# Mixer stages of a two-layer encoder as steps between dense matmuls, with x kept in DRAM

## The diff under test

The mixers become generators (`mix_even`, `mix_odd`), one per engine, that yield after every step; the dense stage calls `next(mix)` at fixed places between its matmuls (`steps_at`, by unit and slot: a token unit has 12 slots, one per half token tile, a feature unit two). All engines take the same steps in the same order.

- The even order is now bqk, lowrank, bv, aq, ak, bg, av, outb, outa. 97 steps stand from bv to outa: 17 gate steps in bv and aq, 14 state steps in ak, 25 value steps in ak and bg, 7 turn steps in av, 30 attention rounds and 4 turns in av, outb and outa. `out0` becomes two times 8 units over half of the rows: outb (gated half, runs while attention goes on) and outa. Heads are the outer loop of the attention rounds.
- The odd order is cq, gates, ck, then cv and co mixed; 60 steps stand from ck to out1. `gate_biases` with its memsets is the first of them, at ck0.
- Banks: dense features use 2 pairs instead of 3 (gu and down still 3), tokens 4 banks instead of 6, the steps the other four; scores, values and turned differences have one buffer where two stood.
- `x` is written to DRAM by ACT's queue before the first and third norm, its place serves as scratch space, and POOL's queue brings it back before `outb0` and `out1` add to it.
- Modulation parts: 24 (not 32) stand in the even projections, from bqk2 to aq3, loaded after the norm has read x; 56 (not 48) stand in the first feed-forward. The gains of the mixers' norms are columns now, applied as a scale when turned tiles are copied; silu and sigmoid are applied when bg and co are taken from PSUM. POOL's products go. The distance band is made before the first norm.

The diff, cut to its core:

```diff
+            for name, count, kind, ks in (("bqk", 4, "feature", KD), ("lowrank", 1, "narrow", KD), ("bv", 2, "token", KD),
+                  ("aq", 4, "feature", KD), ("ak", 4, "feature", KD), ("bg", 2, "token", KD),
+                  ("av", 2, "token", KD), ("outb", KD, "feature", KD // 2), ("outa", KD, "feature", KD // 2)):
+            u.pair = u.n % (3 if base in ("gu", "down") else 2)
+            u.banks = [(tokens + m) % 4 for m in range(TILES)]
-        ATT_ITERS = [(t, h) for t in range(TILES) for h in range(A_HEADS)]
+        ATT_ITERS = [(t, h) for h in range(A_HEADS) for t in range(TILES)]
+        EARLY = 6 * MOD_PARTS
+        for name, n, count in (("bqk0", 2, 2), ("bqk0", 3, 3), ("lowrank0", 0, 3), ("bv0", 0, 4), ("bv0", 1, 4),
+                               ("aq0", 0, 2), ("aq0", 1, 2), ("aq0", 2, 2), ("aq0", 3, 2)):
+        for n in range(2):
+            place("bv0", n, (0, 2, 4, 6, 8, 10))
+        for n in range(4):
+            place("aq0", n, (0, 1) if n == 0 else (0,))
+        for n in range(4):
+            place("ak0", n, (0, 0, 1, 1) if n < 3 else (0, 0, 1))
+        for n in range(2):
+            place("bg0", n, range(12))
+        place("av0", 0, range(0, 10))
+        place("av0", 1, range(12))
+        for n in range(KD):
+            place("outb0", n, (0, 1))
+        place("outa0", 0, (0, 1, 2))
...
         def _(pool):
+            pool.wait_ge(x_spilled, 16)
+            pool.wait_ge(normed_ready, KD)
+            mod_loads(0, EARLY)
+            pool.wait_ge(ob_full, len(B_ITERS))
+            pool.dma_start(x[:].rearrange("p k t -> p (k t)"), x_kept).then_inc(x_back, 16)
+            pool.wait_ge(group_full, groups_before["gu00"])
+            mod_loads(EARLY, len(MOD_ORDER))
+            pool.wait_ge(x_spilled, 32)
+            pool.wait_ge(w_ready, TILES * len(STEPS))
+            pool.dma_start(x[:].rearrange("p k t -> p (k t)"), x_kept).then_inc(x_back, 16)
...
         def _(pe):
+            def mix_steps(u, slot, mix):
+                if mix is not None:
+                    for _ in range(steps_at.get((u.i, slot), 0)):
+                        next(mix)
             def feature_tile(u, operand, before=None, mix=None):
+                    if k + 1 == u.ks // 2:
+                        mix_steps(u, 0, mix)
                 last.then_inc(group_full, 1)
+                mix_steps(u, 1, mix)
+            def token_units(us, mix):
+                            if k + 1 == KD // 2:
+                                mix_steps(u, 2 * t, mix)
                         last.then_inc(group_full, 1)
+                        mix_steps(u, 2 * t + 1, mix)
+            def mix_even():
+                for c in range(5):
+                    if c:
+                        turn_kd(c - 1)
+                    yield
+                    if c == 4:
+                        break
+                    if c:
+                        pe.wait_ge(kd_taken, c)
+                    logits(c)
+                    yield
+                    yield
+                    yield
...
+                def a_scores(it):
+                    if it:
+                        pe.wait_ge(biased_ready, 2 * it)
...
+                for kind, j in ATT_PLAN:
+                        if j < n:
+                            a_scores(j)
+                        if 2 <= j < n + 2:
+                            turn_diff(j - 2)
+                        if 3 <= j < n + 3:
+                            a_values(j - 3)
+                    yield
...
+            feature_units("bqk0", after_norm(0))
+            narrow_unit("lowrank0", NARROW_E)
+            token_units(phase["bv0"], mix)
+            feature_units("aq0", mix=mix)
+            feature_units("ak0", mix=mix)
+            token_units(phase["bg0"], mix)
+            token_units(phase["av0"], mix)
+            feature_units("outb0", operand=turned(4), mix=mix)
+            feature_units("outa0", lambda k: pe.wait_ge(mix_lo, B_HEADS + k + 1), turned(0), mix)
...
         def _(act):
+            def spill():
+                act.dma_start(x_kept, x[:].rearrange("p k t -> p (k t)")).then_inc(x_spilled, 16)
+            def turned(n, dst, out, gain):
+                act.wait_ge(mix_full, n + 1)
+                for s in range(2):
+                    last = fn(seq(dst, s), out[s], ACT.Copy, scale=gain)
...
         def _(dve):
+            def gate_biases():
+                dve.wait_ge(late_loaded, LATE)
+                dve.wait_ge(x_spilled, 32)
+                dve.wait_ge(group_full, groups_before["gates1"] + 1)
+                v.memset(z_cv[:, :, :, C_V:C_V + 1].rearrange("p h t o -> p (h t o)"), 1.0)
                 for b in range(2):
+                    last = v.memset(diag[b][:], 0.0)
+                last.then_inc(diag_zero, 1)
                 link(v.memset(i_row[:], 0.0))
                 link(v.memset(lf_row[:], 0.0))
+                link(v.memset(m_row[:], 0.0))
```

More of the change, by code:

```diff
@@ L70, in plan_units, with add @@
     units, at = [], 0
[L72 removed]
+    def add(name, numbers, kind, ks=KD):
         nonlocal at
[L74 removed]
+        for n in numbers:
             slots = 2 if kind == "token" else 1
@@ L369, in build @@
         bank_user = {}
+        tokens = 0
         for u in units:
             base = u.name.rstrip("0123456789")
-            if base in ("out", "down", "gates"):
+            if base in ("out", "outa", "outb", "down", "gates"):
                 by = "dve"
@@ new lines, in build @@
+        place("av0", 0, range(0, 10))
[3 more added lines that the diff above has]
+        place("outa0", 0, (0, 1, 2))
+        even_steps = sum(c for (i, _), c in steps_at.items())
+        assert even_steps == N_GATE + N_STATE + N_VALUE + N_TURN + len(ATT_PLAN), (
+            even_steps, N_GATE, N_STATE, N_VALUE, N_TURN, len(ATT_PLAN))
+        ODD_PLAN = ["gates", "rows", "columns", "first"]
+        for n in range(len(STEPS)):
+            for t in range(TILES):
+                ODD_PLAN.append((n, t))
@@ new lines, in build @@
+        ODD_PLAN.insert(ODD_PLAN.index((5, 0)), ("finish", 0))
+        ODD_PLAN.append(("finish", 1))
+        ODD_PLAN += [("turn", 0), ("finish", 2), ("turn", 1), ("turn", 2), ("finish", 3), ("turn", 3)]
+        odd_units = phase["cv1"] + phase["co1"]
+        odd_units.sort(key=lambda u: u.i)
+        place("ck1", 0, (0,))
+        place("ck1", 1, (0,))
+        place("ck1", 3, (1,))
+        place("cv1", 0, (0,))
+        left = len(ODD_PLAN) - 4 - 7
+        for k, u in enumerate(odd_units[1:7]):
+            for slot in range(12):
+                if slot % 3 < 2 and left:
+                    steps_at[u.i, slot] = 1
+                    left -= 1
@@ L482, in rows @@
+        u = odd_units[7]
+        while left:
+            steps_at[u.i, 0] = steps_at.get((u.i, 0), 0) + 1
+            left -= 1
+        for slot in (1, 3, 5, 7, 9, 11):
+            steps_at[u.i, slot] = 1
+        place("out1", 0, (4,))
+        assert sum(c for (i, _), c in steps_at.items()) - even_steps == len(ODD_PLAN)
         def rows(weight):
@@ L1036, in _ @@
+            for g in range(FG):
+                feature_units(f"gu1{g}", after_norm(3) if g == 0 else None)
+                down_units(1, g)
             norm_sums(4)
@@ L1102, in take_low @@
                 for s in range(2):
-                    last = fn(seq(low, s), pair(0)[s][0:NARROW_E, :], ACT.Copy)
+                    last = fn(seq(low, s), pair(u.pair)[s][0:NARROW_E, :], ACT.Copy)
                 last.then_inc(free_act, 1)
@@ new lines, in _ @@
+            run(phase["ak0"][2:], take_features(after_mods(EARLY // MOD_PARTS, lambda n: z_a[:, 4 + n, :]), lambda n: 1.0), mix)
+            run(phase["bg0"], take_tokens(lambda n, t: z_bg[:, n, t, :], ACT.Silu), mix)
+            run(phase["av0"], take_tokens(lambda n, t: z_av[:, n, t, :]), mix)
+            run(phase["outb0"], take_nothing, mix)
+            run(phase["outa0"], squares_of(1), mix)
+            norm(1, 1)
+            feed_forward(0)
+            spill()
+            norm(2, 0)
@@ L1350, in _ @@
+            run(phase["out1"], squares_of(3), mix)
+            norm(3, 1)
+            feed_forward(1)
             norm(4, None)
```

1272 lines of the change are left out of this document (676 added, 596 removed).

## The computation

```
for i in range(2):
    sh1, sc1, g1, sh2, sc2, g2 = split(silu(c) @ w_mod[i] + b_mod[i], 6)
    h = rmsnorm(x, norm1_g[i]) * (1 + sc1) + sh1
    mix = even_mixer(h) if i == 0 else odd_mixer(h)
    x = x + g1 * mix
    h = rmsnorm(x, norm2_g[i]) * (1 + sc2) + sh2
    x = x + g2 * (silu(h @ w_g) * (h @ w_u)) @ w_down
return rmsnorm(x, final_g)
```

## Where the time went without the edit

| | |
|---|---|
| median of 3 runs (lowest, highest) | 2269.53 us (2260.77, 2273.3) |
| the profiled execution | 2271.29 us |
| its span, first to last instruction | 2269.5 us |
| mean granted TensorE clock | 0.93 |
| DMA | 162.40 MB, mean 72 GB/s |

### Its profile

One profiled execution on the slowest core, in us unless ns is written; L12 is line 12 of the kernel. 1 busy time (PEld: TensorE's weight loads), 2 busy tenths in 40 slices (PEclk: granted clock), 3 DMA queues, 4 the chain that ended last, 5 costly groups with the idle time before them and its releaser, 6 DMA issues.

```text
span 2269.5 us, 28625 instructions
## 1 busy us (share of the span) xinstructions
PE 2067.2 (91%) x12081; PEld 1771.2 (78%) x12081; DVE 988.2 (44%) x1852; ACT 594.0 (26%) x1070; POOL 97.1 (4%) x148
## 2 busy tenths in 40 slices
PE   7899976268989999999998899977889999999998
PEld 2789964156878888888887789945678888888887
DVE  1844448543366565563225411168543222222223
ACT  3312236511232111211123322254223211221123
POOL 2011000200000100000000000030000000000000
PEclk9899979555989999999998999988989999999999
DMA  7344310000124444442212111100012212222212
GB/s 267 94 132 140 103 38 1 19 1 1 56 58 138 130 130 121 126 125 65 66 54 58 39 56 56 59 17 1 28 47 66 65 56 66 65 63 59 66 54 77
DMA packets 209575, 162.40 MB, mean 72 GB/s; under 512 B 9964, under 2 KB 196424, under 8 KB 208424
## 3 DMA queue, kind: packets, MB, share of 16 engines
q1 hardware_dynamic: 197280, 117.67, 17.2%
q0 software_dynamic: 12016, 42.38, 6.1%
q10 hardware_dynamic: 152, 0.53, 0.1%
HBM read 157.40 MB, written 3.15 MB: 71 GB/s over the span
## 4 chain that ended last, share of the span: by engine, by line
PE 86%; DVE 8%; ACT 4%; issue 1%; DMA 1%; SPq 0%; ACTq 0%; DVEq 0%
PE bank L705 57%; PE bank L692 11%; PE bank L720 5%; PE bank L667 1%; PE bank L970 1%; PE bank L649 1%; PE bank L899 1%; PE bank L913 1%; PE bank L835 1%; PE bank L907 1%; PE bank L773 1%; DMA wide<-in_w_mod_dram 1%; PE bank L782 1%; PE bank L824 1%; DVE diff L1573 1%
## 5 line engine op out<-in xcount | busy, mean ns | idle before, releaser
L705 PE MATMUL bank<-h_hi,w_hi 128*128 128x256 f32 (+1 forms) x1792 | 459.6, 338 | 6.0 <-DVE lf_row L1678 4.8
L705 PE MATMUL bank<-h_hi,w_lo 128*128 128x256 f32 (+1 forms) x1792 | 458.1, 337 | 0.0
L1387 DVE TENSOR_TENSOR w_lo<-raw,w_hi 128x1024 fp32r<-128x1024 f32 (+2 forms) x187 | 238.0, 1276 | 503.7 <-ACT w_hi L1072 503.7
L705 PE MATMUL bank<-h_lo,w_hi 128*128 128x256 f32 (+1 forms) x1792 | 456.2, 336 | 0.0
L705 PEld LDWEIGHTS bank<-h_hi,w_hi 128*128 128x128 f32 x1792 | 337.0, 189 | 45.6 <-issue 6.5
L705 PEld LDWEIGHTS bank<-h_lo,w_hi 128*128 128x128 f32 x1792 | 338.3, 189 | 38.2
L705 PEld LDWEIGHTS bank<-h_hi,w_lo 128*128 128x128 f32 x1792 | 337.5, 188 | 37.3
L1072 ACT ACTIVATE w_hi<-raw 128x1024 fp32r<-128x1024 f32 (+3 forms) x188 | 204.3, 1090 | 235.8 <-DMA raw<-in_ffn_w_down_dram 128.3
L692 PE MATMUL bank<-w_hi,h_hi 128*128 128x256 f32 x672 | 192.1, 286 | 7.6 <-DVE w_lo L1387 7.6
L1406 DVE SCALAR_TENSOR_TENSOR mod_acc<-mod_raw,c_cols,mod_acc 128x512 f32<-128x512 f32 x280 | 191.3, 746 | 14.7 <-DMA mod_raw<-in_w_mod_dram 14.7
L692 PE MATMUL bank<-w_lo,h_hi 128*128 128x256 f32 x672 | 191.5, 285 | 0.0
(11 more groups left out here) (238 smaller groups left out, 2048.1 us busy)
## 6 DMA issues: line engine op xcount, KB each, us to landing
raw<-in_ffn_w_gu_dram SPq DMA_DIRECT2D x176, 256.0 KB, 3.4
mod_raw<-in_w_mod_dram POOLq DMA_DIRECT2D x80, 512.0 KB, 4.3
raw<-in_ffn_w_down_dram SPq DMA_DIRECT2D x64, 256.0 KB, 3.2
wide<-in_w_mod_dram SPq DMA_DIRECT2D x8, 1024.0 KB, 24.0
raw<-in_odd_w_in_dram SPq DMA_DIRECT2D x16, 512.0 KB, 4.6
raw<-in_even_w_in_dram SPq DMA_DIRECT2D x24, 256.0 KB, 5.6
raw<-in_even_w_in_dram SPq DMA_DIRECT2D x12, 512.0 KB, 4.9
raw<-in_ffn_w_down_dram SPq DMA_DIRECT2D x32, 192.0 KB, 2.6
```

The source lines that it names most:

```text
L705: last = mm(pair(u.n % PAIRS)[s], wk[a], seq(operand[o][:, k, :], s), start=(k == 0 and n == 0), stop=(k == u.ks - 1 and n == 2))
L1387: v.tensor_tensor(lo, r, hi.bitcast(F32), ALU.subtract).then_inc(unit_split, 1)
```

## Expected

PE was taken as the bound, busy 91% of the span, but waiting for DVE at low clock in the attention, gated and recurrent stages. 2271.3 - 211 saving + 72 losses = 2132, less 1.8: 2130 us, range 2065 to 2205.

## Measured

| | before | after |
|---|---|---|
| median of 4 runs each, run side by side (lowest, highest) | 2269.93 us (2260.77, 2273.3) | 2148.22 us (2147.13, 2153.75) |
| the profiled execution, its span | 2271.29, 2269.5 us | 2147.13, 2145.1 us |
| mean granted clock | 0.930 | 0.965 |

A forecast was written before the change was run, and what follows sets the result against it.

The forecast's parts named there:

- Saving of 211 us, 156 even and 55 odd: Attention, gated and recurrent stages, run between dense halves without a wait, cost only their work at full clock: 211 us saved.
- The even block's 100: Even mixer block, norm to norm: expected to save about 100 us, the recurrent stage about 40.
- Gate steps, 14: In bv and aq, PE stalls on the gate chain: first two combinations 6 us each, third 2, fourth none; 14 lost.
- Modulation parts, 8 late: 24 parts in bqk2 to aq3 come 8 us late; those in bv cost nothing, without cover 24 us.
- Clock after stalls, 9: PE runs at the lower clock level after three stalls of 6 to 8 us, 3 us each: 9 lost.
- Turns, rounds, tail: 7 + 11 + 5: Turns in av0 lose 7 us, attention rounds 3 in av and 8 in outb, the last head's chain in outa 5.
- Value steps and mixture at nothing: bg's value steps fit under their slots; mixing costs nothing, at the other end 0.1 us at 157 steps, 16 us.
- Odd steps "nothing": Recurrent steps lose nothing: DVE needs 2.1 us a step against a slot of at least 1.45 + 1.7.
- the prediction's own first sign of being right: No stretch without dense matmuls between the first projection and outa, or from ck to out1.
- The terms that the sum had for the odd block: Recurrent stage losses: waiting for the gates' bank 4.5 us, six score products sharing one bank 5, finishes and last turn 6.
- Start +2: Distance band and its scaling, moved ahead of the first norm on DVE's path, cost 1.1 us and a copy: 2.
- The rival "slow clock spreads": Small operands hold the clock down, so bv, aq, ak and bg run at 1.2 GHz: 184 us more, 2314; chance 0.08.

The follow-up runs named there:

- odd block with its stalls mended: Changed kernel with five moves together: ACT split earlier, first token unit's split earlier, two score-product banks, earlier gate memsets, later head turns; 2113.0 us.
- the lumped runs: Changed kernel with bg's 24 value steps run twelve in a row per unit (2146.8 us) or all 24 in a row (2155.34 us).
- the warmed kernel before: Kernel before plus 64 unread dense matmuls ahead of the value iterations, finished heads' norms moved behind the last iteration; median 2264.56 us, ratio 0.9982.
- e1: Changed kernel with ACT rounding the next unit's weights one token tile earlier in the odd layer's token units; 2136.63 us, ratio 0.9409.
- e8: Changed kernel with the first token unit's weight split done in the unit ahead of it, in both layers; 2142.77 us.
- run 40: No run label: "run" is a verb, 40 us a duration, in the changed kernel with all 24 value steps in a row; 2155.34 us.
- e2: Changed kernel with the first six score products of the recurrent stage alternating between two PSUM banks; 2146.56 us.

## Review

### Why the prediction was right, and where it was not

- **Saving of 211 us, 156 even and 55 odd.** The idea held: a stage mixed with dense halves costs about its work at full clock. The odd block with its stalls mended saved 450.8 - 398.8 = 52 of the 55, though some 4 of these are the wait for `w_lo`, which stood in the kernel before too.
- **The even block's 100 is in part luck.** By the earlier trace rows its 156 are 99 us of idle time and 56 of half clock, so the sum left PE idle 112.0 - 99 + 45 (stalls) = 58 us and busy 471.9 - 56 + 9 = 425 (estimates). Measured are 46.2 and 435.7: two misses of some 11 us that cancel. In the odd block they add up: 55.1 - 39 + 15.5 = 32 idle and 395.7 - 16 = 380 busy, measured 41.5 and 392.7.
- **Gate steps, 14.** Measured 15.1, in three waits. But the longest was 10.4 and not 6, and thinning the waits out gained nothing, since what PE did not wait it worked at half clock.
- **Modulation parts, 8 late.** Some 5 by the run that shortened them, out of the `gt` and the `w_lo` wait. Whether those in bv cost nothing no run shows: that run shortened all 24, and taking four out of bv made the waits for `gt` longer.
- **Clock after stalls, 9.** From 117 to 189 us the clock is 0.87, 72 x 0.13 = some 9 us (an estimate). But the sum had no such term for the odd block, where 1233.5 to 1264 us at 0.64 alone are 30.5 x 0.36 = 11.
- **Turns, rounds, tail: 7 + 11 + 5.** PE idles 5.7 us from 349 to 412 and 9.8 from 412 to 495. Of that the turns in av are 2.3 us, the rounds about 4, and 8.8 are three waits for `z_a` at the turns of finished attention heads, for which the sum had only the last head's; that tail is 2.4 (PE's wait at 503.9 us). The total, 18 against 23, is near; the parts are not. (The 9.1 and 8.1 us a unit in outb come from no row; with its 2.6 us a round PE would need 2 x 4.7 = 9.4.)
- **Value steps and mixture at nothing: the mixture was mis-sized.** In the changed kernel's bg, dense, step, dense:

```profile
284.72 0.71 PE L952 MATMUL bank<-q_e,k_e 64*128 64x128 f32 x4
285.36 0.49 PE L964 MATMUL bank<-z_bv,att_sum 128*128 128x128 f32 x2
285.78 0.65 PE L970 MATMUL bank<-states,q_e 64*64 64x128 f32 x6
286.36 0.39 PE L778 MATMUL bank<-w_hi,h_hi 128*128 128x256 f32 x1
...
287.98 0.71 PE L952 MATMUL bank<-q_e,k_e 64*128 64x128 f32 x4
```

  A slot takes 287.98 - 284.72 = 3.26 us; the step is 1.64 and twelve dense matmuls alone are 1.45, so 0.17 us go with each step. Times 157 that is some 27 us (an estimate, from this one form of step), against nothing in the sum and 16 at its other end. The row that the sum relied on, 2.10 us, is a stretch of a chain without the whole change in it: from start to start in that trace twelve take 2.17 (572.91 to 575.08). The step itself was 1.5 in the sum. In the time of the lumped runs, 22 or 23 changes fewer, these 4 us are within the scatter.
- **Odd steps "nothing": this is the step that failed.** I compared DVE's 2.1 us a step with the slot and so argued from busy time. What counted was order: ACT's 1.9 us of rounding came late in its queue, DVE waited for it with the steps' scan and `h_o` behind, and PE for those: 16.4 us. The other part is clock. At cv's start PE waits 4.2 us for `w_lo` in both kernels. Before, dense matmuls follow and the clock is 1.00 again 3.5 us later (1333.5 to 1337.0). In the changed kernel the decay rows and the six score products, one step, stand there without a dense matmul from 1236.4 to 1252.0, against the prediction's own first sign of being right, and the clock is 0.50 until about 1256. Mending the wait gave 12 us, 3.7 of them idle time. The terms that the sum had for the odd block came out: 4.8 for the gates' bank (9.6 against 4.8; predicted 4.5), 6.4 for the six score products (5), 4.2 at a finished head's turn (L896, at 1479 us, put down to "issue", with a split of 2.35 us on DVE just before; predicted 6 with the finishes).
- **x through DRAM at nothing** was right. **Start +2** can't be told: the first norm comes at 59.0 to 60.6 us in the changed kernel and its variants, and at 57.7 to 61.3 in the kernel before and its two, whose start is the same.
- **The rival "slow clock spreads"** gave as reason that small operands may hold the clock down. They don't lower it (24 in a row at 1.00), though once it was low it stayed low under them for 28 us. The Trainium skill (TensorE: Matmul & The Clock Gate, section "A second HAM failure mode: psum-queue depth-cycling") tells of a kernel in which brief idling between groups of matmuls makes the clock swing. In av and outb, where PE idles 15.5 of 146 us in short waits, the granted clock is 1.00 and 0.96, so that is hardly borne out there. The score products are nearer to it: with 0.5 to 0.7 us of waiting between them they stayed at 0.50, and without these waits the clock rose while they ran (the last section).

Still open: what would shorten the gate chain's waits without slowing what stands beside it, and whether the executions of the warmed kernel before that took 2268 us and more lost the clock at one of its waits.

### What to carry to other kernels

When a step is put between dense work, look not only at whether each engine has time for it but at what stands ahead of it in each in-order queue, the split of the next unit's weights above all, and on which other engine that one waits. A short stall costs its length once and slow clock behind it: in the odd block, for each microsecond of idle time that an edit removed, PE's busy time fell by some 0.4 us where dense work follows the stall (run e1) and by 2.3 us where the score products do (run e8). So mend stalls of 2 to 3 us before redistributing work, and judge by the length of the block that the edit touches.

### What the runs showed of the hardware

I had not expected the granted clock to depend so much on what it was. The same value steps run 40 us at 1.00 when they start there, and 28 us fully busy at 0.50 once a wait of 1.7 us has let it fall; in none of these runs did they bring it back. Behind dense matmuls it came back within 4 us (1357.8 to 1361.4), but not only there. In the kernel before it rose to 1.00 behind the chunk states, 64x64 matmuls back to back, and was lost again after the next wait, of 1.95 us. And with two banks (run e2) it rose while the score products ran without waits. First the kernel before, then the run with two banks:

```profile
483.00:487.00 4.00, 4.00 (x70) 4.00 (x68) 4.00 (x16) 0.00 (x0) 0.00 (x0) 0.50 0.00 0
487.00:490.40 3.40, 1.03 (x18) 0.60 (x11) 2.60 (x11) 0.00 (x0) 0.00 (x0) 1.00 0.00 0
```

```profile
1246.60:1249.80 3.20, 3.20 (x7) 2.00 (x7) 1.83 (x4) 1.34 (x4) 0.00 (x0) 0.50 0.00 0
1249.80:1252.30 2.50, 2.50 (x8) 0.81 (x6) 2.16 (x4) 2.01 (x5) 0.00 (x0) 0.98 0.00 0
```

Why it rose there and not under the value steps, no run tells. So what the mixture gave the gated stage was not steps that run faster beside dense work, but dense work close behind every stall; where none stood, at the first score products, the clock stayed low.
